# Tuned 16-stage network on one core: own buffers for the first two weight chunks behind a layer norm, and the statistics in another place of PE's order

**Profiler page.** The page is one execution under the profiler, slowest core; times in us unless marked ns, Lnnn a source line. Parts: engine busy times, 40 slices in busy tenths (PEclk is TensorE's granted clock), DMA queues, the critical chain, the costliest instruction groups (busy, mean ns, idle before and its releaser), DMA issues. The chain is left out here.

```text
span 3967.4 us, 46155 instructions
## 1 busy us (share of the span) xinstructions
PE 3706.2 (93%) x18324; PEld 3014.1 (76%) x18324; DVE 1703.8 (43%) x2060; ACT 1368.3 (34%) x1828; POOL 612.7 (15%) x523
## 2 busy tenths in 40 slices
PE   8999987999999999887899989998999899998998
PEld 6888765888888888565788868776888687877886
DVE  2224463322422244753422254555664445547642
ACT  2223432322332243322322143344443423445432
POOL 2102002210311030130311041003111210012110
PEclk9999998999999999877999999998999999999999
DMA  3222211222222222000122233222222323222222
GB/s 138 95 90 80 92 52 43 88 100 89 94 85 100 87 93 85 28 1 17 70 95 89 95 114 111 103 70 88 95 95 91 116 101 117 77 93 85 95 89 81
DMA packets 62088, 340.09 MB, mean 86 GB/s; under 512 B 7024, under 2 KB 11520, under 8 KB 32768
## 3 DMA queue, kind: packets, MB, share of 16 engines
q1 hardware_dynamic: 61952, 338.19, 24.0%
HBM read 331.87 MB, written 6.29 MB: 85 GB/s over the span
## 5 line engine op out<-in xcount | busy, mean ns | idle before, releaser
L382 PE MATMUL bank<-x_hi,w_hi 128*128 128x512 f32 (+1 forms) x3680 | 1428.8, 388 | 144.2 <-POOL x_lo L2448 47.8
L383 PE MATMUL bank<-x_lo,w_hi 128*128 128x512 f32 (+1 forms) x3680 | 1411.3, 384 | 0.0
L384 PE MATMUL bank<-x_hi,w_lo 128*128 128x512 f32 (+1 forms) x3680 | 1410.6, 383 | 0.0
L351 DVE TENSOR_TENSOR w_lo<-raw,w_hi 128x2048 fp32r<-128x2048 f32 (+2 forms) x326 | 689.6, 2116 | 1000.2 <-ACT w_hi L346 999.6
L382 PEld LDWEIGHTS bank<-x_hi,w_hi 128*128 128x128 f32 x3680 | 708.3, 192 | 308.0 <-issue 102.3
L346 ACT ACTIVATE w_hi<-raw 128x2048 fp32r<-128x2048 f32 (+2 forms) x326 | 567.4, 1741 | 743.1 <-PE bank L384 737.5
L384 PEld LDWEIGHTS bank<-x_hi,w_lo 128*128 128x128 f32 x3680 | 707.0, 192 | 132.5
L383 PEld LDWEIGHTS bank<-x_lo,w_hi 128*128 128x128 f32 x3680 | 708.5, 193 | 129.5 <-issue 1.0
L382 PE MATMUL bank<-f_g_hi,w_hi 128*128 128x512 f32 (+1 forms) x770 | 287.7, 374 | 0.0
L384 PE MATMUL bank<-f_g_hi,w_lo 128*128 128x512 f32 (+1 forms) x770 | 285.6, 371 | 0.0
L383 PE MATMUL bank<-f_g_lo,w_hi 128*128 128x512 f32 (+1 forms) x770 | 285.6, 371 | 0.0
(11 more groups left out here) (427 smaller groups left out, 3467.7 us busy)
## 6 DMA issues: line engine op xcount, KB each, us to landing
raw<-in_weights SPq DMA_DIRECT2D x222, 1024.0 KB, 4.8
raw<-in_weights SPq DMA_DIRECT2D x96, 704.0 KB, 4.0
raw<-in_weights SPq DMA_DIRECT2D x8, 768.0 KB, 4.3
x_kept<-X SPq DMA_DIRECT2D x2, 2048.0 KB, 10.8
X<-x_kept SPq DMA_DIRECT2D x2, 2048.0 KB, 10.0
work<-in_rpb SPq DMA_DIRECT2D x12, 256.0 KB, 5.1
stats<-in_rpb SPq DMA_DIRECT2D x12, 256.0 KB, 5.2
X<-in_x SPq DMA_DIRECT2D x8, 256.0 KB, 6.2
```

The costliest lines, as they stand in the source:

```text
L351: dve.tensor_tensor(w_lo[:, s, 0:size], raw[:, s, 0:size], w_hi[:, s, 0:size].bitcast(F32), ALU.subtract).then_inc(lo_ready.sem, 1)
L382: pe.matmul(out, w_hi[:, s, w], hi(k), start=first and n == 0, stop=False, skip_group_check=not group)
L383: pe.matmul(out, w_hi[:, s, w], lo(k), start=False, stop=False, skip_group_check=not group)
L384: mm = pe.matmul(out, w_lo[:, s, w], hi(k), start=False, stop=last and n == len(kts) - 1, skip_group_check=not group)
```

**Timings so far.**

- median of 3 runs: 3968.88 us (3968.82 to 3969.61)
- profiled execution, its time / its span: 3969.09 us / 3967.4 us
- PE busy / PEld / DVE / ACT / POOL: 3706.2 / 3014.1 / 1703.8 / 1368.3 / 612.7 us
- PE share of the span: 93%
- DMA, mean: 86 GB/s
- granted TensorE clock, mean: 0.958 of full speed

**Computes.**

```python
def layer_norm(x, g, b):
    xf = x.astype(jnp.float32)
    mu = jnp.mean(xf, -1, keepdims=True)
    var = jnp.mean(jnp.square(xf - mu), -1, keepdims=True)
    return ((xf - mu) * lax.rsqrt(var + LN_EPS) * g + b).astype(x.dtype)

def swiglu_ffn(x, wi, wo):
    gate, up = jnp.split(x @ wi, 2, axis=-1)
    return (jax.nn.silu(gate) * up) @ wo

for l in range(DEPTH):                       # first_block
    x = layer_norm(alpha * x + 0.5 * swiglu_ffn(x, ffn1_wi[l], ffn1_wo[l]), ln_g[l, 0], ln_b[l, 0])
    mix = even_mixer(x, ...) if l % 2 == 0 else odd_mixer(x, ...)   # in-projection, recurrence, out-projection
    x = layer_norm(alpha * x + mix, ln_g[l, 1], ln_b[l, 1])
    x = layer_norm(alpha * x + 0.5 * swiglu_ffn(x, ffn2_wi[l], ffn2_wo[l]), ln_g[l, 2], ln_b[l, 2])
```

**Patch.** The first two chunks of a stage behind a joined layer norm no longer go to `w_hi` and `w_lo` but to buffers of their own: behind a SwiGLU the part of `g_hi`, `g_lo` (tiles 11 to 18) that is read first now, behind a mixer two new ones. Behind a mixer both chunks are rounded and split before the stage ends, behind a SwiGLU the first before and the second in the lead. The third chunk is split at the end of the lead. The down-projection's last two tiles take their second half of the contraction first. The sums for the first half's statistics stand between the halves in PE's order, the statistics behind three more steps of the contraction; those of the second half come behind all 8 tiles of the lead instead of three. In the mixers' out-projection the shift is the mean of two tiles, applied when four are there.

```diff
 def last_tiles_together(pieces):
-    return pieces[[*range(n - 4), n - 4, n - 2, n - 3, n - 1]]
+    return pieces[[*range(n - 4), n - 3, n - 1, n - 4, n - 2]]
 ...
+        def early_hi(act, nb, c, v):
+            act.wait_ge(raw_loaded[c % 2], (c // 2 + 1) * 16)
+            act.wait_ge(chunk_used.sem, PRIME + nb.gone)
+            act.activation(nb.early[v][0], raw[:, c % 2, :], ACT.Copy).then_inc(hi_ready.sem, 1)
+        def early_lo(dve, nb, c, v):
+            dve.wait_ge(hi_ready.sem, PRIME + c + 1)
+            dve.tensor_tensor(nb.early[v][1], raw[:, c % 2, :], nb.early[v][0].bitcast(F32),
+                              ALU.subtract).then_inc(lo_ready.sem, 1)
+        def third_hi(act, c):
+            act.wait_ge(raw_loaded[c % 2], (c // 2 + 1) * 16)
+            act.wait_ge(chunk_used.sem, PRIME + c - 3)
+            act.activation(w_hi[:, c % 2, :], raw[:, c % 2, :], ACT.Copy).then_inc(hi_ready.sem, 1)
 # lead_vector
                     if t == 0 and k == 0:
                         half_residual(dve, nb, 1, 0)
-                    elif t == 0 and k == 1:
-                        one_chunk(split_lo, dve, n0)
+                    elif t == 0 and k == 2 and nb.one_early:
+                        early_lo(dve, nb, n0 + 1, 1)
+                    elif t == 0 and k == 4:
                         half_residual(dve, nb, 1, 1)
-                if t == 0:
-                    one_chunk(split_lo, dve, n0 + 1)
+            third_lo(dve, n0 + 2)
 # lead_scalar
-            one_chunk(split_hi, act, n0)
+            if nb.one_early:
+                early_hi(act, nb, n0 + 1, 1)
 ...
-                        elif k == 2:
+                        elif k == 4:
                             square_half(act, nb, 1, 1)
-                        elif k == 4:
+                        elif k == 7:
                             half_square(act, nb, 1)
-                        elif k == 5:
-                            one_chunk(split_hi, act, n0 + 1)
-                        elif k == 7:
                             half_scale(act, nb, 1)
+            third_hi(act, n0 + 2)
 # lead_pool
-                if q == 1:
+                if q == 2:
                     half_part_sum(pool, nb, 1)
 # lead_tensor
-                    if t == 0 and k == 2:
-                        half_sums(pe, nb, 1)
-                        half_stats(pe, nb, 1)
+                if t == 0:
+                    half_sums(pe, nb, 1)
+                    half_stats(pe, nb, 1)
 # half_tiles
+            half_sums(pe, nb, 0)
             for v, (s, at, ks) in enumerate(tiles):
-                out, n = bank[nb.banks[v]][:, HS:S], len(ks) // 2 + 2
+                out, n = bank[nb.banks[v]][:, HS:S], 3
                 mm = linear(pe, out, s, at, ks[:n], ...)
                 if v == 0:
-                    half_sums(pe, nb, 0)
                     half_stats(pe, nb, 0)
 # swiglu
-                            linear(pe, bank[4 + v][:, :], (c6 + v) % 2, 0, range(0, FH), g, h, ...)
-                        half_tiles(pe, nb, [((c6 + v) % 2, 0, range(FH, FT)) for v in range(2)], ...)
+                            linear(pe, bank[4 + v][:, :], (c6 + v) % 2, 0, range(FH, FT), g, h, ...)
+                        half_tiles(pe, nb, [((c6 + v) % 2, 0, range(0, FH)) for v in range(2)], ...)
+                        early_hi(act, nb, n1 + 2 * KT, 0)      # before the squares of tiles 6 and 7
-                        for v in range(2):
-                            half_residual(dve, nb, 0, v)
+                        half_residual(dve, nb, 0, 0)
+                        early_lo(dve, nb, n1 + 2 * KT, 0)
+                        half_residual(dve, nb, 0, 1)
 # mixer_out
-                            if 2 * j + 2 == BEFORE:
-                                shift_tensor(pe, acc)
+                            if j == 1:
+                                shift_tensor(pe, acc, 2)
-                        for k in range(BEFORE):
+                        for k in range(KT - 2):
                             square_scalar(act, k, accq, sq)
+                            if k >= KT - 4:
+                                early_hi(act, nb, n0 + n + k - KT + 4, k - KT + 4)
-                                centre_vector(dve, 2 * j + v, 1.0 / ALPHA, bank[2 * (j % 2) + v])
-                        half_shift(dve, nb)
+                                centre_vector(dve, 2 * j + v, 1.0 / ALPHA, bank[2 * (j % 2) + v], 4, 2)
+                        half_shift(dve, nb, 2)
+                        for v in range(2):
+                            early_lo(dve, nb, n0 + n + v, v)
                         for v in range(2):
                             half_residual(dve, nb, 0, v)
-                        sums_pool(pool, acc, accq, sq, KT - 2)
+                        sums_pool(pool, acc, accq, sq, KT - 2, 2)
```

More of the change, by code:

```diff
@@ L200 @@
     p: int
+    early: tuple = ()
+    gone: int = 0
+    one_early: bool = False
 class Chain:
@@ L375, in ahead, with wide @@
             return body
+        def wide(g, k):
+            return g[:, k:k + 4, :].rearrange("p a b -> p (a b)")
         def linear(pe, out, s, at, kts, hi, lo, first=True, last=True, group=True):
+            wh, wl = (w_hi[:, s, :], w_lo[:, s, :]) if isinstance(s, int) else s
             for n, k in enumerate(kts):
                 w = slice(at + n * P, at + n * P + P)
-                pe.matmul(out, w_hi[:, s, w], hi(k), start=first and n == 0, stop=False, skip_group_check=not group)
-                pe.matmul(out, w_hi[:, s, w], lo(k), start=False, stop=False, skip_group_check=not group)
-                mm = pe.matmul(out, w_lo[:, s, w], hi(k), start=False, stop=last and n == len(kts) - 1,
+                pe.matmul(out, wh[:, w], hi(k), start=first and n == 0, stop=False, skip_group_check=not group)
+                pe.matmul(out, wh[:, w], lo(k), start=False, stop=False, skip_group_check=not group)
+                mm = pe.matmul(out, wl[:, w], hi(k), start=False, stop=last and n == len(kts) - 1,
                                skip_group_check=not group)
@@ L435, in program, with third_lo @@
         halves = (slice(0, HS), slice(HS, S))
-        def one_chunk(step, eng, c):
-            step(eng, c - c % 2, 0, c % 2, plan[c][1])
+        def early_hi(act, nb, c, v):
[10 more added lines that the diff above has]
+            act.activation(w_hi[:, c % 2, :], raw[:, c % 2, :], ACT.Copy).then_inc(hi_ready.sem, 1)
+        def third_lo(dve, c):
+            split_lo(dve, c - c % 2, 0, c % 2, CHUNK)
         def lead_vector(dve, n0):
@@ L521, in lead_tensor @@
                     for v in range(2):
-                        mm = linear(pe, bank[v][:, halves[t]], n0 % 2, (v * KT + k) * P, [k], xt, yt, first=k == 0,
+                        mm = linear(pe, bank[v][:, halves[t]], nb.early[0], (v * KT + k) * P, [k], xt, yt, first=k == 0,
                                     last=k == KT - 1, group=False)
-                    if t == 0 and k == 2:
-                        half_sums(pe, nb, 1)
-                        half_stats(pe, nb, 1)
+                if t == 0:
+                    half_sums(pe, nb, 1)
+                    half_stats(pe, nb, 1)
                 if t == 1:
@@ L531, in lead_tensor @@
                 for v in range(2):
-                    mm = linear(pe, bank[2 + v][:, halves[t]], (n0 + 1) % 2, v * KT * P, range(KT), xt, yt, group=False)
+                    mm = linear(pe, bank[2 + v][:, halves[t]], nb.early[1], v * KT * P, range(KT), xt, yt, group=False)
             mm.then_inc(chunk_used.sem, 1)
@@ L569, in program, with shift_tensor @@
         BEFORE = 6
-        def shift_tensor(pe, acc):
+        def shift_tensor(pe, acc, shift=SHIFT):
             if norm[0] is None:
                 pe.wait_ge(loads_done, 48)
-            pe.wait_ge(zsum_ready.sem, zsum_ready.at(SHIFT - 1))
+            pe.wait_ge(zsum_ready.sem, zsum_ready.at(shift - 1))
             pe.matmul(bank[6][:, :], const["mean_d"], acc, start=True, stop=True).then_inc(mean_ready.sem, 1)
@@ L587, in tail_tensor, with centre_vector @@
                 .then_inc(mean_ready.sem, 1)
-        def centre_vector(dve, n, scale, b):
+        def centre_vector(dve, n, scale, b, before=BEFORE, shift=SHIFT):
             dve.scalar_tensor_tensor(out=X[:, n, :], in0=b[:, :], scalar=scale, in1=X[:, n, :],
                                      op0=ALU.mult, op1=ALU.add).then_inc(z_ready.sem, 1)
-            if n < BEFORE - 1:
+            if n < before - 1:
                 return
-            if n == BEFORE - 1:
+            if n == before - 1:
                 dve.wait_ge(mean_ready.sem, mean_ready.at(1))
-            for k in range(BEFORE) if n == BEFORE - 1 else [n]:
+            for k in range(before) if n == before - 1 else [n]:
                 dve.wait_ge(z_ready.sem, z_ready.at(k + 1))
-                dve.scalar_tensor_tensor(out=X[:, k, :], in0=bank[6][:, :], scalar=-float(KT / SHIFT), in1=X[:, k, :],
```

(34 more changed lines are left out.)

**Predicted.** PE was taken to bound the kernel and to starve at the five joined layer norms. Gains of 10 (sums), 22 (leads) and 12 us (clock) made 44 us, to 3925 us, range 3906 to 3945.

**After the run.** The kernel now needs 1.3% less time.

The kernel after took 3916.82 us (median of four runs, 3914.22 to 3919.20) against 3969.03 us before: a ratio of 0.9868 (95% interval 0.9851 to 0.9885), 52 us less. Its profiled execution took 3915.04 us, with a span of 3913.3 us and a mean granted clock of 0.966 (before 0.958).

A forecast was written before the change was run, and what follows sets the result against it.

The forecast's parts named there:

- the mixers' wait for the sums: At the two mixers' ends, PE waits 7.6 us each for GpSimd's sums; an earlier start leaves 2.5 us of each, 10 us won.
- the waits in the leads: At the five boundaries' leads, PE waits 33.9 us for x_lo; with splits no longer in the way, 22 us go.
- the clock: After PE's waits at the five boundaries the granted clock falls to half, costing some 18 us; shorter waits win back 12 us.
- The rival: Early rounding and splits wait for late weights; sums hold PE 4 us more at each of five boundaries: 3990 us; slower 0.05.

**Why the time came out where it was forecast, and which steps of the forecast failed.**

The change took 52 us (1.3%) off the kernel; 44 were forecast, and the range held the result. The main cause: PE waited less for the statistics and the normalised tiles of the five joined layer norms. The five stretches of PE's order in which a stage ends, its layer norm is made and the next stage begins (the boundaries) went from 352.9 to 308.2 us between the same matmuls: 27.8 us less idle time of PE, and 16.9 us less time in its matmuls, by a higher granted clock. By experiments these 44.7 us divide in three.

- **The mixers' shift from two tiles: 20.2 us.** GpSimd begins its row of ten sums 11 us earlier (in the first mixer 9.6 us ahead of the boundary's first matmul instead of 1.3 us behind it). With splits and order as before the change, the shift alone took away the two waits of 7.6 us for the sums (347.3 to 327.1 us in the five boundaries; the 347.3 us are of a single run). With all the rest of the change in place and only the shift put back, the waits were 13.8 us each, the boundaries took 17.9 us more, and the kernel took 3937 us instead of 3917.
- **The splits (VectorE's taking of a weight chunk's low part) moved out of the lead, and the new order of the statistics: 18.9 us together,** and not the sum of two parts. With the splits alone put back the boundaries took 4.7 us more than after the change, with the order alone 1.1 us more, with both 18.9 us more (3940 us in all). PE's waits show why. In the leads the two nearly add up: 33.8 us with both put back, 23.5 us with the splits alone put back, 16.3 us with the order alone put back, 9.1 us with neither. But the waits for the layer norm's statistics grow the other way: none, then 2.1 us for the sums, 7.9 us for residuals that stand behind the early splits on VectorE, and 14.7 us for the sums. So PE's idle time is 33.9, 27.3, 24.4 and 25.6 us: the second measure takes about as much at the end of a stage as it gives in the next lead. The time at half clock goes with it, 47.3 us with both put back and 20.1 to 20.6 us otherwise. Of the 18.9 us, 8.3 are PE's idle time and 10.6 the clock.
- **What is left with these taken back: 5.6 us,** all at the first boundary, where a wait of 4.3 us for a bank that VectorE freed late was gone (in the whole change 1.8 us of it are back). By the trace it is the third chunk, whose split now stands earlier on VectorE; this was not tried alone. The forecast did not have it.

That the sum came so near is in part luck. Forecast were 10 us from the mixers' wait for the sums, 22 from the waits in the leads (the first matmuls of the next stage) and 12 from the clock, 44 in all. Measured at the boundaries were 0.5, 24.8 and 16.9 us, and 2.5 us from a wait that the forecast did not have: 44.7 in all. The term that failed was made up by the others.

Step by step, as the forecast had it:

*The waits in the lead, 33.9 us, of which 22 were to go.* Size right: 9.1 us are left, 24.8 went. The place was misread. The forecast put the wait of 2.9 us down to a split in front of the second half's variance. The timeline of the kernel before shows it in the first half:

```profile
391.95 1.90 ACT L346 ACTIVATE w_hi<-raw 128x2048 fp32r<-128x2048 f32 x1
...
393.75 0.50 ACT L482 ACTIVATE x_hi<-X,cols 128x256 fp32r<-128x256 f32 x1
...
393.88 2.29 DVE L351 TENSOR_TENSOR w_lo<-raw,w_hi 128x2048 fp32r<-128x2048 f32 x1 [3.78 <-ACT w_hi L346]
...
394.73 2.73 POOL L510 TENSOR_TENSOR x_lo<-X,x_hi 128x256 fp32r<-128x256 f32 x2 [1.87 <-ACT X L483]
...
396.81 0.58 PE L382 MATMUL bank<-x_hi,w_hi 128*128 128x256 f32 x1 [2.93 <-POOL x_lo L510]
```

GpSimd's operations there are tiles 6 and 7 of the first half (six of the first half stand before them; the second half begins at 399.04 us). ScalarE's rounding of a weight chunk, 1.90 us, stood in front of tile 6's x_hi (the tile's rounded part), and VectorE's split then ran beside GpSimd's x_lo (what is left of the tile), so that two operations, 0.73 us each where no split ran beside them, took 2.73 us. What stood between the statistics and PE was right in kind; who held whom was not.

*The mixers' wait for the sums, 15.2 us, of which 10 were to go.* This step failed by its size: 11.1 us were left, and behind the SwiGLUs came 3.6 us of the same wait that were new, so 0.5 us went in all. The shift did remove the wait whole; the early splits on VectorE and the sums' earlier place in PE's order brought it back. The forecast left 2.5 us of each 7.6 for these splits, as a queue ahead of the residuals; 5.6 us were measured. It had not counted that the two engines block each other: GpSimd's last sum of the row took 3.31 instead of 1.30 us beside a split, and the two splits took 6.69 us together, so that GpSimd then sat idle for 2.65 us until the residual behind them. With the splits in the lead the wait was 1.0 us; with each behind a residual that idle time was gone, but another sum ran beside a split, and the wait was 4.9 us. In time the loss is small (the lead gets back what the end loses: the mixers' two boundaries took 119.8 us with the splits in the lead and 120.7 us with the change as it is).

*The clock, 18 us at stake, 12 to be won.* Right in kind, too small: 16.9 us were won at the boundaries. The forecast read only some of the stretches at half clock; in all there were 64.4 us at the boundaries before and 20.6 after.

*The rival, early rounding and splits that wait for late weights, so that the sums hold PE 4 us longer at each boundary.* It came in part: 4.6 us of wait in each of two mixers, by the comparison of 5.6 with 1.0 us, and 1.1 to 1.3 us behind each of the three SwiGLUs. Late weights had a part behind the SwiGLUs alone, where ScalarE's early rounding waited 4.1 us in all for its chunks. It did not come as a loss, since the shift and the leads gave more.

What is left, 9.4 us of the profiled span, lies outside the boundaries, where little of the code is changed: 3579.3 us before and 3569.9 us after, 6.2 us of the difference behind the fifth boundary. How much of the program runs at the lower clock shifts from kernel to kernel, so this part is not to be credited to the change with certainty.

**What to carry to other kernels.**

Ask what a row of sums on GpSimd waits for, and start it with fewer inputs: a shift from two tiles instead of four was worth 20 us, nearly half of the gain. Undo each of two remedies and both before crediting either, and add up all of the waits: here the two nearly added up in the wait that they were meant for, and much of the gain went into another wait. And keep VectorE's operations with two inputs from SBUF away from the last operations of a GpSimd chain that someone waits for: there a split of 2.29 us made one sum of the chain take 2 us longer.

**What the runs showed of the hardware beyond what was expected.**

With less idle time came a higher clock: at the five boundaries 27.8 us less idle time went with 16.9 us less time in the matmuls. This is no fixed rate. With the mixers' shift alone put back, 16.5 us more idle time made 17.9 us, though the time at half clock rose from 20.6 to 41.1 us: much of it fell into the waits themselves, where it costs nothing (in the first mixer 9.6 of 13.7 us).

The same instructions do not take the same time in two kernels. Everything outside the five boundaries, where the kernels differ in little more than the place of the mixers' shift, took from 3569.9 us (after) to 3584.5 us (splits back in the lead) in eight profiles, a spread of 14.6 us; the part behind the fifth boundary alone from 1982.4 to 1993.1 us. The granted clock goes with a part of it: outside the boundaries 256.4 us ran at half clock before and 232.0 us after. An edit's worth of 5 us can't be read from the whole kernel's time here; between the same matmuls of the edited stretch it can: four boundaries of the kernel with shift, splits and order put back came within 0.2 us of the kernel before.
